# A hybrid decoder step: input and memory products from rounded high and low parts, layer 1's queries and keys channel-major, and its convolution placed beside more products

**Profile.** One profiled execution on the slowest core, in us unless ns is written; L12 is line 12 of the kernel. 1 busy time (PEld: TensorE's weight loads), 2 busy tenths in 40 slices (PEclk: granted clock), 3 DMA queues, 4 the chain that ended last, 5 costly groups with the idle time before them and its releaser, 6 DMA issues.

```text
span 2126.4 us, 22935 instructions
## 1 busy us (share of the span) xinstructions
PE 1915.0 (90%) x8421; PEld 1408.6 (66%) x8421; DVE 1203.6 (57%) x1141; ACT 1007.8 (47%) x999; POOL 409.7 (19%) x215
## 2 busy tenths in 40 slices
PE   5898896899997977688789999999999999999987
PEld 2456434599994634433458878787887878788775
DVE  1215123444433398312248878787887878787775
ACT  0214113332311005521227777777776777777653
POOL 2220000000002012001012322322232232223243
PEclk8999999999999997699869999999999999999999
DMA  8422414544426222340619999999999999999994
GB/s 264 152 99 85 129 40 136 172 157 138 158 99 236 100 84 80 89 134 25 238 50 353 380 349 390 335 394 337 387 381 332 388 335 393 335 389 375 345 342 159
DMA packets 236735, 497.83 MB, mean 234 GB/s; under 512 B 14994, under 2 KB 46883, under 8 KB 236654
## 3 DMA queue, kind: packets, MB, share of 16 engines
q1 hardware_dynamic: 220117, 478.50, 62.8%
q0 software_dynamic: 4544, 13.57, 1.8%
q10 hardware_dynamic: 12008, 4.93, 0.9%
HBM read 480.46 MB, written 17.35 MB: 234 GB/s over the span
## 4 chain that ended last, share of the span: by engine, by line
PE 79%; DVE 9%; issue 4%; ACT 3%; DMA 2%; POOL 1%; ACTq 1%; SPq 1%; DVEq 0%; POOLq 0%
PE bank L995 40%; PE bank L478 14%; PE bank L875 7%; PE bank L895 3%; DVE big L2417 3%; PE bank L926 2%; PE bank L518 1%; ACTq L1805 1%; PE bank L1047 1%; PE bank L832 1%; PE bank L642 1%; DVE small_ring_r L2546 1%; ACT big_r L1529 1%; PE bank L1014 1%; DVE big L2413 1%
## 5 line engine op out<-in xcount | busy, mean ns | idle before, releaser
L2546 DVE TENSOR_TENSOR small_ring_r<-small_ring,big_r 128x2048 fp32r<-128x2048 f32 x168 | 441.1, 2654 | 42.1 <-ACT big_r L1529 41.9
L1529 ACT ACTIVATE big_r<-small_ring 128x2048 fp32r<-128x2048 f32 x214 | 405.6, 1915 | 90.9 <-DMA small_ring<-in_we_up 42.7
L995 PE MATMUL bank<-big_r,hT_r 128*128 128x512 f32 x1024 | 386.3, 395 | 9.0 <-DVE small_ring_r L2546 7.4
L995 PE MATMUL bank<-small_ring_r,hT_r 128*128 128x512 f32 x768 | 302.7, 394 | 0.0
L995 PE MATMUL bank<-big_r,kM_r 128*128 128x512 f32 x704 | 276.2, 392 | 0.0
L478 PE MATMUL bank<-small_ring,hT 128*128 128x512 f32 (+1 forms) x512 | 235.6, 617 | 20.4 <-ACT hT L1529 15.0
L995 PEld LDWEIGHTS bank<-big_r,hT_r 128*128 128x128 f32 x1024 | 193.5, 189 | 49.4 <-issue 9.7
L995 PE MATMUL bank<-big_r,PT_r 128*128 128x512 f32 x768 | 211.2, 395 | 0.4 <-DVE PT_r L2567 0.4
L1529 ACT ACTIVATE small_ring_r<-big 128x2048 fp32r<-128x2048 f32 x96 | 183.2, 1915 | 54.1 <-DMA big<-in_we_up 28.4
L1458 POOL TENSOR_TENSOR small_ring_r<-small_ring,big_r 128x2048 fp32r<-128x2048 f32 x24 | 121.9, 5079 | 402.3 <-ACT big_r L1529 402.3
L2546 DVE TENSOR_TENSOR big_r<-big,small_ring_r 128x2048 fp32r<-128x2048 f32 x72 | 178.3, 2490 | 28.4 <-ACT small_ring_r L1529 28.3
(11 more groups left out here) (356 smaller groups left out, 2476.5 us busy)
## 6 DMA issues: line engine op xcount, KB each, us to landing
small_ring<-in_we_gate SPq DMA_DIRECT2D x80, 1024.0 KB, 5.7
small_ring<-in_we_up SPq DMA_DIRECT2D x64, 1024.0 KB, 5.7
big<-in_we_down SPq DMA_DIRECT2D x64, 1024.0 KB, 5.8
big<-in_we_up SPq DMA_DIRECT2D x48, 1024.0 KB, 6.5
small_ring<-in_we_down SPq DMA_DIRECT2D x48, 1024.0 KB, 5.5
big<-in_we_gate SPq DMA_DIRECT2D x32, 1024.0 KB, 5.5
small_ring<-in_w_gate SPq DMA_DIRECT2D x11, 1024.0 KB, 5.4
small_ring<-in_w_up SPq DMA_DIRECT2D x11, 1024.0 KB, 7.9
```

Of the source, the lines that this page charges most:

```text
L995: ins = mm(dst, x_hi_lo[xa][kk], wcols, start=(m < 2 or j == 0) and kk == 0 and (xa, wa) == (0, 0), stop=(m < 2 or j == STAGES - 1) and kk ...
L1529: return A(out, in_, ACT.Copy)
L2546: V.tensor_tensor(low[i % PRING], raw[i % PRING], high[i % PRING].bitcast(F32), ALU.subtract) \
```

**Old kernel.**

| | us |
|---|---|
| median of three runs | 2128.96 (2128.27 to 2128.97) |
| the profiled execution, its own time | 2128.16 |
| its span | 2126.4 |
| TensorE busy | 1915.0 (90%) |
| VectorE busy | 1203.6 (57%) |
| ScalarE busy | 1007.8 (47%) |
| GpSimd busy | 409.7 (19%) |
| read from memory | 480 MB, 234 GB/s over the span |

**Reference program.**

```python
# layer 0
z = h @ w_in                     # 1024 -> p, q, k, v (512 each) and fl (8)
y = concat[pool_mixer(p), forgetting_attention(rmsnorm(q), rmsnorm(k), v, fl)] @ w_out
# layer 1
z = h @ w_in                     # 1024 -> a, g, q, k, v (512 each)
u = a * sigmoid(g);  y_c = silu(layernorm(conv31_depthwise(u)))
y = concat[y_c, stick_breaking_attention(q, k, v)] @ w_out
# both layers
k_mem = rmsnorm(mem @ w_ck);  v_mem = mem @ w_cv      # 256 memory tokens
x = x + cross_attention(...);  x = x + ffn(...)       # layer 0: dense SwiGLU 2816
                                                      # layer 1: top-2 of 8 experts, 3584 each
```

**Change tried.**

- **Rounded parts.** `phase` takes one piece (half of a 1024 x 512 weight) of a product. w_ck, w_cv, q, k, v, p of layer 0 and w_ck, g, a, w_cv, q, k, v of layer 1 all go through it: 26 pieces. The high part lies in one of three buffers in `big` (`hi_piece`), so ScalarE's copy (`weight_hi`) waits for the product of three pieces before (`hi_free`); the low part takes the place of the raw piece. VectorE makes it, and in layer 1 GpSimd does for nine of fourteen pieces. Tokens and memory are split too (`tokens_T_hi`, `tokens_T_lo`, `memory_hi`, `memory_lo`), and the forget gate's weight (`wfr`).
- **Layer 1.** The order of products is w_ck, g, a, w_cv, q, k, v (before: w_ck, w_cv, a, g, q, k, v). q and k are channel-major; ScalarE copies q to its places with the scale, k is transposed back for the output. VectorE interleaves the taps of two channel groups.
- **Queues.** The constant loads go from ScalarE's to SP's queue, behind the third weight. In layer 0 the sample values are loaded behind p, in layer 1 four keys of the second half before the wait for `y_mix`.
- **FFN banks.** Gate and up use banks 3 and 4, and what follows the FFN waits for each of its output banks alone.
- **Experts.** The hidden parts have two buffers and, for the last stage, bank 7. Its transposes stand between the two halves of the down product before, and ScalarE and VectorE have its parts between two weight pieces.

```diff
+            def phase(key, q, x, group, tiles=None):
+
+                pe.wait_ge(*lo_ready(key, q))
+                w = [p_.rearrange("p (k n) -> p k n", k=KD // 2) for p_ in (hi_piece(key, q), lo_piece(key, q))]
+                for i in (range(NCH) if tiles is None else tiles):
+                    if q == 0:
+                        phase_banks[i] = open_bank(*group(i))
+                    b = phase_banks[i]
+                    for k in range(KD // 2):
+                        kk = q * (KD // 2) + k
+                        for xa, wa in ((0, 0), (1, 0), (0, 1)):
...
+                            if tiles is None:
+                                ins = mm(bank[b][:, 0:T], w[wa][:, k, i * P:(i + 1) * P], x[xa][kk], start=first, stop=last)
+                            else:
+                                ins = mm(bank[b][0:ROWS[i], :], x[xa][kk][:, i * P:i * P + ROWS[i]], w[wa][:, k, :],
+                                         start=first, stop=last)
...
+        def hi_free(key, q):
+
+            i = hi_index(key, q) - 3
+            if i < 0:
+                return None
+            old = (HI_SLOTS[key[1]][i // 2], key[1])
+            return at("w_used", *old) if i % 2 == 0 else banks.of(*releases.get(old, ("fl",)))
...
             sp.dma_start(mem, a["mem_prompt"][0].rearrange("(t p) d -> p t d", p=P)).then_inc(*sets("mem_in", 0, by=16))
             stream_load(0)
+            stream_load(1)
             sp.dma_start(x[:, 0:2, :], a["x_prompt"][0].rearrange("(t p) d -> p t d", p=P)).then_inc(*sets("x_in", by=16))
             sp.dma_start(x[0:NSAMP, 2, :], a["x_sample"].rearrange("b s d -> (b s) d")).then_inc(*sets("x_in", by=16))
-            stream_load(1)
+            stream_load(2)
...
-                if l == 1:
-                    sp.wait_ge(*at("y_mix", NCH - 1))
-                    value_loads(st, 0)
                 for j in range(8):
+                    if l == 1 and j == 4:
+                        sp.wait_ge(*at("y_mix", NCH - 1))
+                        value_loads(st, 0)
                     key_load(st, 1, j)
...
+            def conv_tap(c, j):
+
                 accp = conv[:, c, 0:SEQ]
...
+                    dve.wait_ge(conv_p, (c // 2) * 2 * CW + 2 * (j - 1) + c % 2 + 1)
+                    ins = V.scalar_tensor_tensor(accp, inp, cw[:, j, c:c + 1], accp, ALU.mult, ALU.add)
+                ins.then_inc(conv_p, 1)
...
+            for c0 in (0, 2):
+                for c in (c0, c0 + 1):
+                    dve.wait_ge(*taken("a", c))
+                for j in range(CW):
+                    conv_tap(c0, j)
+                    conv_tap(c0 + 1, j)
+                    if j == CW // 2:
+                        conv_samples(c0)
+                conv_samples(c0 + 1)
...
                 for j in range(1, STAGES):
                     if j + 1 < STAGES:
                         product(0, j + 1)
-                    hidden_transpose(j)
                     if j + 1 < STAGES:
+                        hidden_transpose(j)
                         product(1, j + 1)
...
-                    down_product(j)
+                    down_product(j, (lambda: hidden_transpose(STAGES - 1)) if j + 2 == STAGES else None)
```

More of the change, by code:

```diff
@@ L389, in used, with hidden_bank @@
             return primed(moe_used, n * NPIECE + (2 * PRODUCTS.index((m, j)) + 2))
+        def hidden_bank(j, last):
+            return 7 if j == STAGES - 1 and not last else 6
         def taken(*key):
@@ new lines, in _ @@
+            for q in range(2):
+                for t in range(TILES):
+                    pe.wait_ge(*taken("tc", 3, t, q))
+                phase(("g", 1), q, xs, channels_of("g"))
+            pe.wait_ge(*at("cpre_in"))
+            for n in range(2):
+                b = open_bank("cpre", n)
+                for c in range(NCH):
+                    ins = tr(bank[b][:, c * 120:(c + 1) * 120], PT[n][0:120, c * P:(c + 1) * P],
+                             ident[0:120, 0:120])
+                ins.then_inc(full[b], 1)
@@ L948, in _ @@
+            for t in range(TILES):
+                b = open_bank("ut", UNIT["k", 1, t])
+                for c in range(NCH):
+                    ins = tr(bank[b][0:ROWS[t], c * P:(c + 1) * P], kN[:, c, t * P:t * P + ROWS[t]], ident)
+                ins.then_inc(full[b], 1)
+            phase(("v", 1), 1, xs, rows_of("v", 1), range(TILES))
             pe.wait_ge(*taken("a", NCH - 1))
@@ L998, in split_product @@
                     ins.then_inc(moe_used, 1)
+                    if q == 0 and between is not None:
+                        between()
             def scatter(i, done):
@@ L1820, in _ @@
-            const_load(PT[1][4:4 + CW, :], a["conv_w"][0])
-            memory(0)
+            memory_hi(0)
+            weight_hi(("ck", 0), 0)
+            weight_hi(("ck", 0), 1)
+            weight_hi(("cv", 0), 0)
+            for t in range(2):
+                unit_squares(UNIT["mk", 0, t])
+            weight_hi(("cv", 0), 1)
+            for t in range(2):
+                act.wait_ge(*at("u_ss", UNIT["mk", 0, t]))
+            norm_squares(0)
+            for t in range(2):
+                unit_spread(UNIT["mk", 0, t])
@@ new lines, in tokens_T_lo @@
+            def tokens_T_lo(j):
+                take("tc", j, 2, 1)
+                for kh in range(2):
+                    for t in range(TILES):
+                        b, _use = banks.of("tc", j, t, kh)
+                        dve.wait_ge(*at("xs_hi", j, t, kh))
+                        cols = slice(t * P, t * P + ROWS[t])
+                        V.tensor_tensor(xs_lo[:, 4 * kh:4 * kh + 4, cols],
+                                        bank[b][:, :].rearrange("p (k c) -> p k c", k=4)[:, :, 0:ROWS[t]],
+                                        xs_hi[:, 4 * kh:4 * kh + 4, cols].bitcast(F32), ALU.subtract).then_inc(free[b], 1)
@@ L2252, in cross_attention @@
                         keys_out(stage, 1, range(8))
-            def memory(l):
-                to_hT(("mem", l), range(2))
-                for t in range(2):
-                    unit(UNIT["mk", l, t])
             for p_ in prime["dve"]:
```

614 lines of the change are left out of this document (408 added, 206 removed).

**Estimate beforehand.** Gains had to come from TensorE's own work or the waits in front of it. Layer 0 35, layer 1 13, sample keys 4.5 and experts 25 summed to 77.5 us, giving 2051 us, own range 2039 to 2063.

**Effect.** Faster: a run takes 3.6% less time than it did.

The changed kernel takes 2051.9 us in the median of four runs (2049.7 to 2052.7), the kernel before 2128.6 in the same measurement. The ratio is 0.9639, 95% interval 0.9622 to 0.9656: faster by 77 us, where 77.5 were forecast (2051). Measured again beside the experiments, unedited, it gave 0.9625 (0.9596 to 0.9653). The profiled execution has a span of 2050.8 us against 2126.4.

The account below looks back on a forecast made before the run.

Parts of the forecast that it names:

- The start: Beginning to q's first product: constants off ScalarE's queue let q start at 53 instead of 69.09, 16 us gained.
- Rounded products: Layer 0's input and pooling products: three rounded products replace each fp32 one, 14.4 + 5.7 = 20 us gained, splits covered.
- Layer 1: FFN's end to layernorm sums: earlier first tap and interleaved taps, less GpSimd's interference, 13 us gained, bounds minus 3 and 43.
- The exclusion: Layer 1's taps: a VectorE tap and a GpSimd operation exclude each other, adding 42 us of GpSimd's work.
- Sample keys: Layer 1: four second-half key loads no longer queue behind the wait for y_mix, 4.5 us gained.
- Experts: Expert ends: gap before the low part of the hidden tile shrinks from 2.9 to 1.1 us; with clock, 25 us gained.
- The clock term: Expert ends: no lower TensorE clock behind the shortened gap, 1.7 us gained at each of seven ends.
- 1 (taps pass beside GpSimd): Layer 1: GpSimd does not hold up taps, so layer 1 saves 43 us, total 2021; chance 10%.
- 2 (pairing doesn't shorten a tap): Layer 1: interleaving two chains gains nothing per tap, costing 16 us, total 2067; chance 12%.
- 3 (experts keep their pace): Experts: loads set the pace or the low part stays as late, losing the 25 us, total 2076; chance 13%.
- 4 (the start moves little): Start: the tables arrive late on SP's queue, +12 us, total 2063; chance 10%.
- 5 (three buffers as one): Layers 0 and 1: each weight copy waits for the product just before, total 2140, slower; chance 2%.

Follow-up runs that it names:

- Experiment 7: Changed kernel with only the fourteen constant loads put back from SP's queue to ScalarE's, ahead of its first copy: ratio 0.9707 to the kernel before.
- Experiment 8: Changed kernel with the product of the tokens' or memory's low part left out in layer 0, splits kept: 2039.7 us in one run.
- experiment 5: On top of experiment 2, q's first low part and the four tap products also moved from GpSimd to VectorE: ratio 0.9537, again 0.9530, to the kernel before.
- experiment 1: Changed kernel with only layer 1's taps put back into one chain per channel group: ratio 0.9703 to the kernel before.
- experiment 2: Changed kernel with five weight low parts of layer 1 moved from GpSimd to VectorE, between the taps: ratio 0.9601 to the kernel before.
- experiment 3: Changed kernel with GpSimd filling the same five low parts of layer 1 with zeros instead of computing them: 2028.5 us in one run.
- experiment 6: Changed kernel with layer 1's sample value loads put back ahead of the last eight key loads: ratio 0.9648 to the kernel before, beside 0.9625 for the changed kernel.
- experiment 4: Changed kernel with only the experts put back: one hidden buffer, last transposes ahead of the last down product: ratio 0.9768 to the kernel before.

**Why the prediction was right, step by step.**

**Sum.** 77.5 forecast, 77 measured. Some of it is errors that cancel: three stretches gave 6.0 us more than forecast and four 8.2 less, none of them more than 3.4 off. That the sum came within 1 us is luck; that each term came near is not.

**The start** was sized at 16 and gave 19.4. The step too cautious is the first product: 22.5 forecast from a w_ck landing at 18.1, 19.98 measured: ScalarE's copy, which waits for w_ck, started at 15.60. The rest followed: 29.7 us from the first product to q's, 30.5 forecast. Experiment 7 shows 8 us of it to be ScalarE's queue, as the earlier trace rows had it.

**Rounded products** were sized at 20, less 0.7 for the pooling chain, and gave 16.5. From q's first product to the forget gate it was 10.8 instead of 14.4, the pooling products 4.0 instead of 5.7; the forget gate (costed at nothing) gave 1.1 and the pooling chain 0.6. The mis-sized term is the price before. The prediction divided 7.03 by 8, but 7.03 is a record's length, with the pipeline's end in it. From start to start it is 99.06 - 92.19 = 6.87 for eight products, 0.859 each:

```profile
92.19 7.03 PE L478 MATMUL bank<-small_ring,hT 128*128 128x512 f32 x16
99.06 0.60 PE L488 MATMUL bank<-consts,L 128*128 128x128 f32 x4
```

That takes 72 x 0.02 = 1.4 of the 14.4. Missed were also the waits for units between the phases (1.06 and 0.87); together these are 3.3 of the 3.6 that were missing. The clock is not the reason: the mean clock over q, k and v was 0.97 in both kernels. For p the 0.62 was a mean over a stretch at 0.88 and was set against 0.148 at full clock, while the new products ran at 0.89 over their 15.7 us. Experiment 8 shows how thin the cover is.

**Layer 1** is right in each step: first tap at FFN end + 61.6 (62 forecast), a tap 0.398 (0.39), sums at +162.8 (+162). The exclusion was sized at 42 us of GpSimd's work; by experiment 5 it took some 43 of VectorE's time. TensorE stood 10.90 and 18.70 before the sums, 29.6 where 35 were forecast, because v's first low part waited behind GpSimd's second tap product, which waited for VectorE: 7.73 us at 718.75, off the path. Experiments 1, 2, 3 and 5 show the two halves of the argument apart: the pairing is worth 14 us, the exclusion costs some 43, and 20 of these can be had back by giving the work to VectorE.

**Sample keys**: 4.5 forecast, 5.0 measured, experiment 6 the same. That 3.3 us would be lost behind them, and 2.0 in layer 0's attention and FFN, was not forecast and has no known cause. Part of both may be the executions' own spread: the first memory product of layer 1 came between 611.95 and 621.87 in eight profiles of kernels that are alike up to there.

**Experts**: 25 forecast, 27.1 measured. The gap left is 0.5, not the 1.1 I left for GpSimd's hold on VectorE. The waits for the hidden tile fell by 18.2 us (22.0 - 3.8) where 12.6 were forecast. The clock term was right: 7 x 1.7 = 11.9 forecast, 11.4 by the clocks over 7 us behind the seven ends before, though one of them had lost nothing and one 3.1; experiment 4 shows it. 2.6 went the other way, unforeseen: TensorE's waits for VectorE's low parts of weights rose from 7.4 to 8.7, and a wait of 1.3 for the hidden tile stands ahead of a transpose.

**Rivals.** 1 (taps pass beside GpSimd) fell by experiments 2, 3 and 5; 2 (pairing doesn't shorten a tap) by experiment 1; 3 (experts keep their pace) by experiment 4; 4 (the start moves little) by the first product; 5 (three buffers as one) by layer 0's phases, where behind the first product no other waits for a split and the waits between phases are 1.06 and 0.87, for units.

**What to carry to other kernels.**

Put two rows of two engines side by side before giving work to an idle engine: a subtraction on GpSimd cost VectorE some 4.5 us each time, twice what VectorE takes to do it itself (2.28), so taking back from an engine that was "only helping" made the kernel 18.7 us faster. Two dependent chains on VectorE, interleaved, take 23% less time than one after the other. And a short wait in a full TensorE stream costs more than its length where the clock falls behind it, so work that can stand between two halves of a product is worth placing there.

**What the runs showed that I had not expected.**

A GpSimd operation that only writes SBUF (a fill of 2048 columns, 1.8 us) holds up no tap, where one that reads two tiles holds all of them (4.2 to 4.8). GpSimd gets nothing from the gaps between chained taps either: 37.95 = 15.59 + 22.4. A TENSOR_SCALAR that reads one tile is held as well (4.25 us instead of 0.41 in the kernel before). And the length of a gap alone does not decide whether TensorE's clock falls behind it. Over the next 7 us it was 1.00 behind a gap of 2.58 us in experiment 4 and 0.76 behind one of 2.58 in the kernel before; it was 0.77 behind 2.51 and 1.00 behind 3.39. What does decide it, no run here shows.
